# Two transformer blocks on one core: the up stage with weights as the stationary operand, pooling on VectorE, and the first head's row chain in other stages

**Trace summary.** The page is one execution under the profiler, slowest core; times in us unless marked ns, Lnnn a source line. Parts: engine busy times, 40 slices in busy tenths (PEclk is TensorE's granted clock), DMA queues, the critical chain, the costliest instruction groups (busy, mean ns, idle before and its releaser), DMA issues.

```text
span 2610.0 us, 35323 instructions
## 1 busy us (share of the span) xinstructions
PE 2596.1 (99%) x12066; PEld 2172.2 (83%) x12066; DVE 1428.6 (55%) x1772; ACT 1209.8 (46%) x1501; POOL 80.1 (3%) x145
## 2 busy tenths in 40 slices
PE   9999999999999999999999999999999999999998
PEld 7789998888888888888887788888888888888887
DVE  5555665666565664445656555555545454544444
ACT  4545554545454544444544454444444444443443
POOL 2000000000000000003001100000000000000000
PEclk9999999999999999999999999999999999999999
DMA  6666666666666666666656556665666666666664
GB/s 206 188 174 154 165 175 195 185 185 190 185 183 186 184 188 190 192 189 196 193 166 189 165 172 191 192 189 188 185 190 185 193 191 186 192 186 190 212 192 155
DMA packets 359281, 483.57 MB, mean 185 GB/s; under 512 B 22936, under 2 KB 170592, under 8 KB 358944
## 3 DMA queue, kind: packets, MB, share of 16 engines
q1 hardware_dynamic: 352768, 476.13, 61.5%
q0 software_dynamic: 2032, 5.18, 0.8%
q10 hardware_dynamic: 4400, 1.19, 0.2%
HBM read 480.28 MB, written 2.13 MB: 185 GB/s over the span
## 4 chain that ended last, share of the span: by engine, by line
PE 99%; DVE 0%; DMA 0%; ACT 0%; issue 0%; POOL 0%; POOLq 0%; DVEq 0%; ACTq 0%
PE acc L1443 31%; PE acc L1445 30%; PE acc L1444 30%; PE acc L1725 1%; PE acc L1724 1%; PE acc L1726 1%; PE T L1677 1%; PE T L1461 1%; PE X L1687 0%; PE X L1821 0%; PE T L1574 0%; DMA rows_bc<-row_scratch 0%; PE T L1801 0%; PE X L1811 0%; PE X L1473 0%; PE X L1561 0%
## 5 line engine op out<-in xcount | busy, mean ns | idle before, releaser
L858 DVE TENSOR_TENSOR wlo<-raw,whi 128x1024 fp32r<-128x1024 f32 (+1 forms) x916 | 1101.9, 1206 | 986.8 <-ACT whi L491 985.8
L491 ACT ACTIVATE whi<-raw 128x1024 fp32r<-128x1024 f32 (+1 forms) x916 | 950.0, 1044 | 1097.2 <-PE acc L1445 1064.5
L1443 PE MATMUL acc<-whi,xt_hi 128*128 128x512 f32 (+1 forms) x2176 | 842.4, 387 | 4.0 <-DVE wlo L858 4.0
L1445 PE MATMUL acc<-whi,xt_lo 128*128 128x512 f32 (+1 forms) x2176 | 834.7, 384 | 0.0
L1444 PE MATMUL acc<-wlo,xt_hi 128*128 128x512 f32 (+1 forms) x2176 | 834.2, 383 | 0.0
L1443 PEld LDWEIGHTS acc<-whi,xt_hi 128*128 128x128 f32 x2176 | 409.4, 188 | 78.3 <-DVE wlo L858 3.4
L1445 PEld LDWEIGHTS acc<-whi,xt_lo 128*128 128x128 f32 x2176 | 409.2, 188 | 75.5
L1444 PEld LDWEIGHTS acc<-wlo,xt_hi 128*128 128x128 f32 x2176 | 409.5, 188 | 73.6
L1443 PE MATMUL acc<-whi,ht_hi 128*128 128x512 f32 x616 | 240.2, 390 | 0.0
L1445 PE MATMUL acc<-whi,ht_lo 128*128 128x512 f32 x616 | 239.7, 389 | 0.0
L1444 PE MATMUL acc<-wlo,ht_hi 128*128 128x512 f32 x616 | 239.7, 389 | 0.0
(11 more groups left out here) (297 smaller groups left out, 1575.0 us busy)
## 6 DMA issues: line engine op xcount, KB each, us to landing
raw<-in_w_up_dram SPq DMA_DIRECT2D x176, 512.0 KB, 3.6
raw<-in_w_down_dram SPq DMA_DIRECT2D x176, 512.0 KB, 4.6
raw<-in_w_gate_up_dram SPq DMA_DIRECT2D x176, 512.0 KB, 4.3
raw<-in_w_in_dram SPq DMA_DIRECT2D x256, 256.0 KB, 3.3
raw<-in_w_out_dram SPq DMA_DIRECT2D x64, 512.0 KB, 4.6
raw<-in_w_in_dram SPq DMA_DIRECT2D x64, 512.0 KB, 3.7
raw<-in_w_in_dram SPq DMA_DIRECT2D x128, 192.0 KB, 2.9
raw<-in_w_ple_gate_dram SPq DMA_DIRECT2D x32, 512.0 KB, 4.8
```

Of the source, the lines that this page charges most:

```text
L491: act.activation(whi[:, s, :, 0:w.width], raw[:, s, :, 0:w.width], ACT.Copy).then_inc(hi_made, 1)
L858: dve.tensor_tensor(wlo[:, s, :, 0:w.width], raw[:, s, :, 0:w.width], whi[:, s, :, 0:w.width].bitcast(F32), ALU.subtract).then_inc(lo_made, 1)
L1443: pe.matmul(out_, h_, wh_, start=(j == 0 and kk == 0), stop=False)
L1445: done = pe.matmul(out_, l_, wh_, start=False, stop=(j == w.n - 1 and kk == KS - 1))
```

**Starting point.**

| | before |
|---|---|
| profiled execution's own time / its span | 2611.68 / 2610.0 us |
| granted TensorE clock, mean | 0.998 |
| TensorE (PE) busy | 2596.1 us, 99%, 12066 matmuls |
| weight loads (PEld) busy | 2172.2 us, 83% |
| VectorE (DVE) busy | 1428.6 us, 55% |
| ScalarE (ACT) busy | 1209.8 us, 46% |
| GpSimd (POOL) busy | 80.1 us, 3% |
| DMA | 483.57 MB, 185 GB/s |
| chain of waits that ended last | PE 99% |

**Task.**

```python
# block 1: mLSTM heads (4) and forgetting attention (8 heads), then w_out, then
h = rms_norm(x, ffn_norm_g)               # x * rsqrt(mean(x*x) + eps) * g, by token
a, g = split(h @ w_up)                    # 2048 -> 2 x 5632
a = causal_dwconv(a, conv_w, conv_b)      # 3 taps along the tokens, by channel
x = x + (gelu(a) * g) @ w_down
...                                       # a gated embedding
# block 2: chunked attention (16 heads) and, beside it, multiscale_pool(u):
for grp, w in enumerate((2, 4, 8, 16)):   # 256 channels each
    mean[t] = sum(u[max(t+1-w, 0) : t+1]) / min(t+1, w)
    y = (mean - u) @ pool_w[grp]
...                                       # merge, w_out, swiglu, final norm
# mLSTM head: its weights exp(D - m) need cumulative sums and running maxima of the
# gate logits along the tokens ("row chain" below), once for all heads
```

**Patch.** Up stage: the weights become stationary (128 x 128 pieces) and the activations move. `xt_hi` and `xt_lo` lie side by side in one row of 512, so `whi` meets both in one 512-column matmul and `wlo` meets `xt_hi` in one of 256 columns. The result has channels on partitions: four banks of 256 hi and 256 lo columns per window. ScalarE copies the second half, VectorE adds the first and multiplies with a row of token scales, which GpSimd stores to DRAM and loads back on all partitions. Pooling: TensorE turns u, VectorE adds shifted copies and multiplies with counts made by GpSimd. First head: its transposes are issued at other stages, and `m_log_decay`, `m_exp` and `m_weights` of a head move into the next head's first window. Three loops over the attention pairs are written out.

```diff
-        xt_hi = sb("xt_hi", [P, KD, S], F32R)
-        xt_lo = sb("xt_lo", [P, KD, S], F32R)
+        xt = sb("xt", [P, KD, 2, S], F32R)
+        xt_hi, xt_lo = xt[:, :, 0], xt[:, :, 1]
+        a_bank = [acc[0][0], acc[0][1], bank[X1], bank[X2]]
+        g_bank = [acc[1][0], acc[1][1], bank[T1], bank[T2]]
+        a_part, g_part = (buffer[:].rearrange("p t (h c) -> p (t h) c", h=2) for buffer in (a_s, g_s))
...
 # ScalarE
-                after_b = {..., 7: [*before_exp, lambda: m_exp(h)]}
+                after_b = {..., 7: before_exp}
-                    after_a = {3: [lambda: m_gate(prev, pb)], 6: [lambda: m_squares(prev)]}
+                    after_a = {1: [lambda: m_exp(prev)], 3: [lambda: m_gate(prev, pb)], 6: [lambda: m_squares(prev)]}
...
+            def up_low(i, w, blocks, part, done, freed):
+                reached(act, freed, i)
+                act.wait_ge(stage_used, w.end())
+                for c in range(4):
+                    act.activation(part[:, c, :], blocks[c][:, S:2 * S], ACT.Copy).then_inc(done, 1)
...
-                hi(g, {3: [lambda: ffn_evac(phase, i, a)]})
+                    hi(g, {3: [lambda: up_low(i, a, a_bank, a_part, a_low, conv_done)]})
...
 # VectorE
-                after_b = {3: [lambda: m_evac_qk(a)], 5: [lambda: m_copy_kt(h)], 7: [lambda: m_log_decay(h)]}
+                after_b = {3: [lambda: m_evac_qk(a)], 5: [lambda: m_copy_kt(h)]}
-                    after_b[5] = [row_scans, *after_b[5]]
-                    after_b[7] = [col_copy, *after_b[7]]
+                    after_b[4] = [row_scans]
+                    after_b[6] = [col_copy]
-                    after_a = {0: [lambda: m_weights(prev)], 3: [lambda: m_evac_v(prev, pb)],
+                    after_a = {1: [lambda: m_log_decay(prev)], 2: [lambda: m_weights(prev)], 3: [lambda: m_evac_v(prev, pb)],
...
+            def up_sum(i, blocks, part, low, freed):
+                for c in range(4):
+                    dve.wait_ge(low, 4 * i + c + 1)
+                    dve.tensor_tensor(part[:, c, :], blocks[c][:, 0:S], part[:, c, :], ALU.add).then_inc(freed[c], 1)
+
+            def up_a(i, a):
+                up_sum(i, a_bank, a_part, a_low, a_freed)
...
+                dve.wait_ge(rstd_row_landed, 16)
+                dve.tensor_tensor(a_part, a_part, rstd_row[:].to_broadcast([P, 4, S]), ALU.mult).then_inc(a_scaled, 1)
...
-                lo(g, {5: [lambda: conv(i, 2)], 6: [lambda: conv(i, 1)], 7: [lambda: conv(i, 0)]} if phase == "up" else {})
+                lo(g, {4: [lambda: up_a(i, a)], 5: [lambda: conv(i, 2)], 6: [lambda: conv(i, 1)], 7: [lambda: conv(i, 0)]}
+                   if phase == "up" else {})
...
             def r_pool(b, par):
...
                 dve.tensor_copy(dt_s[:, par, :], bank[T2][:, 0:S]).then_inc(bank_read[T2], 1)
+                src = dt_s[:, par, :]
+                for n in range(g + 1):
+                    shift, dst = 2 ** n, u_sum[:, n % 2, :]
+                    dve.tensor_copy(dst[:, 0:shift], src[:, 0:shift])
+                    dve.tensor_tensor(dst[:, shift:S], src[:, shift:S], src[:, 0:S - shift], ALU.add).then_inc(u_step, 1)
...
+                dve.tensor_tensor(src, src, inv_count[:, g, :], ALU.mult).then_inc(u_step, 1)
+                dve.wait_ge(u_step, steps + 1)
+                dve.tensor_tensor(dt_s[:, par, :], src, dt_s[:, par, :], ALU.subtract).then_inc(u_step, 1)
...
 # TensorE
-                               7: [gates_turn, gains_turn]}
-                    after_b = {2: after_b[2], 3: [rows_turn], 5: [cols_turn], 6: after_b[4]}
+                               7: [gains_turn]}
+                    within_a = {7: [gates_turn]}
+                    after_b = {2: [rows_turn, *after_b[2]], 4: [cols_turn], 5: after_b[4]}
-                    after_a = {2: [lambda: m_numerator(prev)]}
+                    after_a, within_a = {3: [lambda: m_numerator(prev)]}, {}
...
+            def multiply_turned(w, blocks, before={}, after={}):
...
+                    for kk in range(KS):
+                        k = KS * j + kk
+                        first, last = j == 0 and kk == 0, j == w.n - 1 and kk == KS - 1
+                        for c in range(4):
+                            cols_ = slice(c * P, (c + 1) * P)
+                            if not last:
+                                pe.matmul(blocks[c][:], whi[:, s, kk, cols_], xt[:, k].rearrange("p h c -> p (h c)"), start=first, stop=False)
+                            done = pe.matmul(blocks[c][:, 0:S], wlo[:, s, kk, cols_], xt_hi[:, k, :], start=False, stop=False)
+                            if last:
+                                done = pe.matmul(blocks[c][:], whi[:, s, kk, cols_], xt[:, k].rearrange("p h c -> p (h c)"), start=False, stop=True)
...
-                multiply(a, xt_hi, xt_lo, before=before, after=after)
-                multiply(g, xt_hi, xt_lo, after={2: [lambda: a_turn("up", i, acc_read[0], a_s)]} if phase == "up" else {})
+                    multiply_turned(a, a_bank, before=before, after=after)
...
+                    multiply_turned(g, g_bank)
...
-                pe.matmul(bank[T2][:, 0:S], s_s[:, w.par, 0, 3 * P:4 * P], weights, start=True, stop=False)
-                pe.matmul(bank[T2][:, P:S], s_s[:, w.par, 1, 3 * P:4 * P], weights1, start=False, stop=True).then_inc(r_pooled, 1)
+                for t in range(T):
+                    done = pe.transpose(bank[T2][:, t * P:(t + 1) * P], s_s[:, w.par, t, 3 * P:4 * P], ident[:])
+                done.then_inc(r_pooled, 1)
...
 # GpSimd
+            pool.dma_start(rstd_scratch.rearrange("(t p) -> p t", p=P), rstd[:, NORM["out"], :],
+                           allow_slow_non_contiguous=True).then_inc(rstd_stored, 16)
+            pool.wait_ge(rstd_stored, 16)
+            pool.dma_start(rstd_row[:, 0, :], ...).then_inc(rstd_row_landed, 16)
```

More of the change, by code:

```diff
@@ L160, in sandwich_kernel @@
     row_scratch = nc.dram_tensor("row_scratch", (MH + FH, S), F32).ap()
+    rstd_scratch = nc.dram_tensor("rstd_scratch", (S,), F32).ap()
     with ExitStack() as ctx:
@@ L213, in sandwich_kernel @@
         with ExitStack() as rel:
-            band, btile = group([("band", [P, G, S + P], F32), ("btile", [P, 2, 2, 2, P], F32)], rel)
+            inv_count, u_sum, btile = group([("inv_count", [P, G, S], F32), ("u_sum", [P, 2, S], F32),
+                                             ("btile", [P, 2, 2, 2, P], F32)], rel)
         with ExitStack() as mix:
@@ L221, in sandwich_kernel @@
         with ExitStack() as hidden:
-            ht_hi, ht_lo = group([("ht_hi", [P, KF, S], F32R), ("ht_lo", [P, KF, S], F32R)], hidden)
+            ht_hi, ht_lo, rstd_row = group([("ht_hi", [P, KF, S], F32R), ("ht_lo", [P, KF, S], F32R),
+                                            ("rstd_row", [P, 1, S], F32)], hidden)
         with ExitStack() as second:
@@ L328, in sandwich_kernel @@
         a_turned = sem("a_turned")
-        g_turned = sem("g_turned")
+        rstd_stored = sem("rstd_stored")
+        rstd_row_landed = sem("rstd_row_landed")
+        a_low = sem("a_low")
+        g_low = sem("g_low")
+        a_scaled = sem("a_scaled")
+        g_scaled = sem("g_scaled")
+        conv_done = sem("conv_done")
+        hid_made = sem("hid_made")
         conv_step = sem("conv_step")
@@ L340, in sandwich_kernel @@
         res_done = sem("res_done")
-        band_set = sem("band_set")
-        band_made = sem("band_made")
+        counts_made = sem("counts_made")
+        u_step = sem("u_step")
         btile_landed = sem("btile_landed")
@@ L593, in mlstm @@
                 after_a = dict(early)
-                after_b = {**early_b, ** {3: [lambda: m_evac_qk(a)], 5: [lambda: m_copy_qt(h)], 7: [*before_exp, lambda: m_exp(h)]}}
+                after_b = {**early_b, ** {3: [lambda: m_evac_qk(a)], 5: [lambda: m_copy_qt(h)], 7: before_exp}}
                 if not first:
                     pa, pb = pair_windows("mlstm", prev)
-                    after_a = {3: [lambda: m_gate(prev, pb)], 6: [lambda: m_squares(prev)]}
+                    after_a = {1: [lambda: m_exp(prev)], 3: [lambda: m_gate(prev, pb)], 6: [lambda: m_squares(prev)]}
                     after_b[2] = [lambda: m_split(prev)]
@@ L645, in _ @@
             w0, w1 = fox_w(0)
-            hi(w0, {3: [lambda: m_gate(MH - 1, m_last)], 6: [lambda: m_squares(MH - 1)]})
+            hi(w0, {1: [lambda: m_exp(MH - 1)], 3: [lambda: m_gate(MH - 1, m_last)], 6: [lambda: m_squares(MH - 1)]})
             pieces = fox_pieces(0, w0)
@@ L668, in _, with up_gelu, up_split, glu_evac @@
             before = ws[-1]
-            def ffn_evac(phase, i, w):
-                norm = NORM["out" if phase == "up" else "out2"]
+            def up_low(i, w, blocks, part, done, freed):
[3 more added lines that the diff above has]
+                    act.activation(part[:, c, :], blocks[c][:, S:2 * S], ACT.Copy).then_inc(done, 1)
+            def up_gelu(i):
+                act.wait_ge(conv_done, i + 1)
```

(140 more changed lines are left out.)

**Effect.** The edit hardly moved the run time (-0.42%).

| | before | after |
|---|---|---|
| median of 6 runs each | 2609.69 us | 2599.8 us (2599.69 to 2600.1) |
| ratio of after to before | | 0.9958, 95% interval 0.9949 to 0.9968 |
| profiled execution / its span | 2611.68 / 2610.0 us | 2599.74 / 2598.1 us |

A forecast was written before the change was run, and what follows sets the result against it. The prediction took TensorE to bound the kernel everywhere, busy 99% of the span. It summed 2610.7 + 4 (products) - 19 (transposes) - 3.5 (pooling) - 5.5 (first head) to about 2587 us, range 2579 to 2599.

The forecast's parts named there:

- transposes -19: Up stage: its 22 groups of eight transposes, 0.87 us each, go, which saves 19 us.
- products +4: Up stage: each of 352 k-tiles goes from six 512-column products to four of 512 and four of 256, 12 ns more.
- That TensorE bounds everything: Whole kernel: TensorE is busy 99% of the span; VectorE and ScalarE count only where they stop the supply of weights.
- where 4 were forecast: VectorE gains some 4 us of work in 45 us per pair, where it is busy about 28; no new stop expected.
- The step that failed: Up stage: a 512-column product costs 228 ns and a 256-column one 117 ns, both read from the trace before.
- The rival that was named: Up stage: 188 ns weight loads can't hide behind 256-column products; 1,408 cost 71 ns more each, +100 us, 2687 us; slower 0.07.
- The argument from the transposes: Against the slower case: eight transposes, each with its own 128x128 load, take 0.87 us, 109 ns apiece.
- The first head, forecast -5.5 us: First head: reading the rows later removes about 3 us of idle TensorE and 2.5 us of slow products at half clock.
- Pooling, forecast -3.5 us: Pooling: two transposes at 109 ns replace a product of about 0.65 us, 8 x 0.43 us saved.

**Why the prediction was wrong.**

The main cause: in the up stage TensorE's products became dearer by about as much as the removed transposes had cost. The stage was forecast to give 15 us (transposes -19, products +4); across it the two traces differ by 2.5 us, and with the up stage of the change alone the kernel took 2608.81 us against 2610.79, a difference that the noise of the times just covers.

- **That TensorE bounds everything held.** It is busy for 100% of the span after, and its share of the chain of waits is 99%. VectorE gained 2.8 us of work a pair of windows where 4 were forecast (ten pairs of the up stage: 281.0 us of busy time before, 309.4 after), and in the up stage it stopped nothing.
- **The step that failed is the price of a pair of products: 228 ns for 512 columns and 117 ns for 256, together 345.** Measured: 353 ns. By place, it is the long product's price that failed: the next start came 236 ns after a 512-column product and 117 after a 256-column one. Six old products at 227 take 1362 ns for each 128 weight rows (a k-tile), four pairs 1412 ns: 50 ns more where 12 were forecast, over 352 k-tiles 17.6 us where 4 were. So the -15 us of the stage shrink to about -2. Against kernels whose products all have one length, the rise splits as follows; these are sums of prices, not two delays that a trace shows apart.
  - One part: 117 ns came from 256-column products whose stationary operand has 16 columns; the new ones load 128. With nearly all up-stage products 256 columns long, each behind a 128-column load, they followed each other at 120.0 ns. With that and 227 for the long ones, a k-tile rises by 4 x (227 + 120) - 6 x 227 = 26 ns, 9 us.
  - The larger part: the prices of two stretches, each of one length, were added, but lengths in turn cost more than their sum, 353 against 347, 4 x 6 = 24 ns a k-tile, 8 us. With all products 512 columns long, in the same layout, the step was 227 ns, so neither the layout, nor weights as the stationary operand, nor writing one bank twice in a row cost anything there; with 384 in place of 256 columns the excess over steady prices was there again, 13 ns a pair. Four long products followed by four short ones left most of it: 2597.8 us in place of 2599.8. What it is inside TensorE was not shown. The kernel before had a sign like it: behind a group of 128-column transposes the second to sixth long product took 232 ns each, the later ones 227.
- **The rival that was named, a weight load of 188 ns that a 256-column product can't hide (+100 us), was rightly given little.** With nearly all products 256 columns long the steps were 120.0 ns while loads were recorded with 192 ns: they overlap, so the recorded time of a load is not what it adds to a step. The argument from the transposes (109 ns apiece with a load each) was weaker than it looked, as their loads are recorded with 141 ns and not 188. The Trainium skill ("TensorE: Matmul & The Clock Gate", "LDWEIGHTS (loading the stationary operand)") gives a load's time in ns as its columns over 1.2. The traces agree in the slope and not in the whole: loads of 128 columns are recorded with 188 ns and loads of 64 columns, where half of the long products' stationary columns were left out, with 134 ns, 54 apart, where 64 / 1.2 is 53 and 128 / 1.2 is 107.
- **The first head, forecast -5.5 us, gave 6.** The 3 us in which TensorE stood still while VectorE waited for the row chain, and the half clock behind it (granted clock 0.50 from 70 to 75 us) are gone: in 47 to 100 us the mean granted clock rose from 0.94 to 1.00, and TensorE is busy throughout.
- **Pooling, forecast -3.5 us, gave 3.6** across the attention pairs (lead of 8.5 us before, 12.1 us behind them). Of this, 8 x 0.43 us is the pooling product itself: it held TensorE for 0.57 us, the two transposes for 0.14 us. No run isolates the first head or pooling, but the two together fit: the whole change took 2599.8 us and its up stage alone 2608.81, a difference of 9.0 us, the sum of both forecasts.

The three gains add up to 12.1 us by the traces and 9.9 by the medians: the profiled execution of the kernel before took 2.0 us more than its median. The forecast of 23.7 us was too high by 13.8: the up stage is 12.5 of it, and those 2.0 us, less the little that the other two gave beyond their forecast, are the rest.

**What to carry to other kernels.**

When a product is priced from another stretch of the trace, its stationary operand must have as many columns as the new one, and its neighbours the same lengths: by steady prices 3 ns for the one and 6 for the other ate most of a gain here, since they were multiplied by 1,408 pairs. On a kernel that TensorE fills to 99%, swapping which operand is stationary pays by the transposes that it saves less the products that it adds; count both in measured steps. The stop of the weight stream cost twice here, 3 us as idle time and 2.5 us at half clock behind it, and moving the readers of one late result out of that stream paid 6 us.

**What the runs showed of the hardware.**

- Products of float32r with a 128-column load followed each other, where all had one length and the granted clock was 1.00 (2.4 GHz), after their columns at 2.4 per ns plus 13 ns, at 256 columns (120.0) as at 512 (227). The Trainium skill ("TensorE: Matmul & The Clock Gate", "Back-to-back issue gap") gives 2.5 ns over the columns for an isolated product and says that loads and products together set the distance in a stream. The steps measured here lie 13 ns over the columns, not 2.5.
- Fewer stationary columns, with as many fewer rows written, made a pair of a 512-column product (operand whi) and a 256-column one (operand wlo) cheaper: with 64 columns of whi it took 341 ns and not 353, with 64 of wlo 347. Which of the two does it was not shown.
- Lengths in turn cost more than their steady prices: 353 and not 347 ns for 512 with 256, 413 and not 400 for 512 with 384. With four short and four long products in turn, the first three long steps averaged 232 to 235 ns and the fourth 228; where eight long ones stood in a row, the last three took 227.
